# An attention stage with TensorE's work in another order, and output-projection matmuls around its last unit

### What is the reference?

```python
s = jnp.einsum('bnqhgd,bnkhd->bhgnqk', qc, kb) * (d ** -0.5)
s = s - slopes[:, :, None, None, None] * dist
s = jnp.where(valid, s, -jnp.inf)
p = jax.nn.softmax(jnp.concatenate([s, sink], -1), axis=-1)[..., :-1]
o = jnp.einsum('bhgnqk,bnkhd->bnqhgd', p, vb)
...
return jnp.concatenate([o_a, o_b], -1) @ w_o
...
h = layer_norm(ALPHA * h + mix, ln1_g[l], ln1_b[l])
```

### Which lines change?

TensorE: the strip Q0 + 1 is now fed in steps like the others (3 steps, the scores of unit 0, 17 steps); for each later unit the order is the turn of unit u, one step, the scores of unit u + 1, the weighting of unit u, 15 steps. Scores and weighting read the keys and values in place of copies of one group, and the weighting writes another bank. The first channel group of the output projection and half of the second stand ahead of the turn of unit 7, the other half between its turn and its weighting; the two products with the high part of the mix go ahead of the third in the first two row tiles. The splits of the mix (`split_mix`, `split_rest`) are put among the steps of unit 7. The residual rows are loaded in two parts, the first a quarter, and the gain and bias ahead of them, with the weights of the second column group in between. Unit 7 no longer has score tiles of its own. `W(engine, sem, n)` waits only where n is above 0.

```diff
+            if u == UNITS - 1:
+                return [BS, BO, PA[0], PA[1]][2 * r + g]
+            return [B0, B1, BS, BO][2 * r + g]
 
         def by_act(k):
             return k % 3 == 2
...
-            def o_loads(nt):
-                for kg_ in range(4):
+            def o_loads(nt, kgs=range(4)):
+                for kg_ in kgs:
                     ring_load(4 * nt + (O0 + kg_), slot(kg_),
                               w_o_v[:, 4 * kg_:4 * kg_ + 4, bass.ds(nt * S, S)], 4)
 
             o_loads(0)
+            o_loads(1, [0])
+            sp.wait_ge(at_ps, UNITS)
+            sp.dma_start(g0[:, :], ln0_g.partition_broadcast(P)).then_inc(ld_gb, 16)
+            sp.dma_start(b0[:, :], ln0_b.partition_broadcast(P)).then_inc(ld_gb, 16)
             sp.wait_ge(mix_lo, 4)
             sp.wait_ge(h_stored, 16 * TT)
...
+            sp.dma_start(r1[:, :, 0:S], h_scr_v[:, :, 0:S]).then_inc(ld_h, 16)
+            o_loads(1, [1])
+            sp.dma_start(r1[:, :, S:], h_scr_v[:, :, S:]).then_inc(ld_rest, 16)
...
                 if r == 1:
                     i.then_inc(pexp, 1)
 
             def turned(u):
                 for i in range(4):
                     act.wait_ge(pt_ps, 4 * u + (i + 1))
-                    act.activation(pT[:, i, :], [BS, BO, B0, B1][i][:, :], ACT.Copy).then_inc(pt, 1)
+                    act.activation(pT[:, i, :], turn_bank(u, *divmod(i, 2))[:, :], ACT.Copy).then_inc(pt, 1)
 
             def mixed(u):
                 act.wait_ge(at_ps, u + 1)
...
+                act.activation(mixT[:, u + HEADS, :], BS[:, :], ACT.Copy).then_inc(at_out, 1)
 
             def out_q(u, j):
 
                 act.wait_ge(strip_mm, u + (Q0 + 1))
                 act.activation(aq[j][:, :], PA[slot(j)][:, :], ACT.Copy, scale=float(HD) ** -0.5).then_inc(strip_out, 1)
 
...
-            q_hi(0, 1)
...
+            q_hi(2)
+            for u in range(UNITS - 1):
+                exps(u, 0)
+                exps(u, 1)
+                out_q(u + 1, (u + 1) % 2)
+                turned(u)
+                if u == UNITS - 2:
+                    act.wait_ge(strip_mm, STRIPS)
+                    split_mix(0)
+                q_hi(u + 3)
+                mixed(u)
+
+            def o_hi(nt, kg_):
+
+                hi(4 * nt + (O0 + 1 + kg_), kg_ % 2, 32 * nt + 16 * ((O0 + 1 + kg_) // 2 + 1))
+
+            exps(7, 0)
+            split_mix(1)
+            exps(7, 1)
+            o_hi(0, 1)
             act.wait_ge(at_out, 4)
...
+            split_mix(2)
             turned(7)
+            o_hi(0, 2)
             mixed(7)
-            for i in range(1, 3):
-                split_mix(i)
             act.wait_ge(at_out, 8)
             split_mix(3)
...
+            o_hi(0, 3)
...
@@ -1585,70 +1571,58 @@
             iteration(HEADS, last=True)
             finish(HEADS)
 
...
-            dve.wait_ge(v_tok, 2)
+            def split_rest(i):
+                dve.wait_ge(mix_hi, i + 1)
+                dve.tensor_tensor(mxl[:, 4 * i:4 * i + 4, :], mixT[:, 4 * i:4 * i + 4, :],
+                                  mxh[:, 4 * i:4 * i + 4, :].bitcast(F32), ALU.subtract).then_inc(mix_lo, 1)
+
             dve.wait_ge(ld_att, 16)
...
+            for u in range(UNITS - 1):
                 biased(u, 0)
                 biased(u, 1)
                 normed(u)
...
             biased(7, 0)
-            normed(6)
+            split_rest(0)
             biased(7, 1)
+            split_rest(1)
             normed(7)
...
-
-            dve.wait_ge(ld_h, 16)
+            split_rest(2)
+            split_rest(3)
+
+
             dve.wait_ge(ld_gb, 64)
 
             def scaled_rows(nt):
                 c = slice(nt * S, (nt + 1) * S)
+                dve.wait_ge(ld_rest if nt else ld_h, 16)
...
-            k_steps(Q0 + 1, slot(1), 0, KD)
 
             def scores(u):
-                j = u % 2
-                pe.wait_ge(at_small, u // 2 + 1)
                 pe.wait_ge(strip_out, u + (Q0 + 1))
-                if u < UNITS - 1:
-                    W(pe, at_out, u)
+                if u == 0:
+                    pe.wait_ge(v_tok, 2)
+                elif u < UNITS - 1:
+                    pe.wait_ge(pt, 4 * (u - 1) + 2)
                 for tp in range(2):
-                    if u == UNITS - 1:
-                        pe.wait_ge(sc_step, 8 * (u - 1) + (5 + 2 * tp))
                     for t in (2 * tp, 2 * tp + 1):
                         for r in range(2):
...
                             i = mm(score_bank(u, r, tp)[:, (t % 2) * 2 * P:(t % 2 + 1) * 2 * P],
-                                   aq[j][q, t * P:(t + 1) * P], kg[q, t * P:(t + 2) * P], start=True, stop=True)
+                                   aq[u % 2][q, t * P:(t + 1) * P], kdup[q, u // 2, t * P:(t + 2) * P], start=True, stop=True)
...
             def turn(u):
+                W(pe, at_out, u)
...
                 pe.wait_ge(pt, 4 * u + 4)
-                if u == UNITS - 2:
...
                     for g in ((0, 1) if t else (1,)):
...
                                    pT[:, 2 * r + g, t * P:(t + 1) * P], start=g == 0 or not t, stop=g == 1)
                 i.then_inc(at_ps, 1)
 
...
+            fed = [0]
+
+            def feed(n):
+
+                for _ in range(n):
+                    v, k = divmod(fed[0], KD)
+                    if v < UNITS - 1:
+                        k_steps(Q0 + 1 + v, slot(1 + v), k, k + 1)
+                        fed[0] += 1
+
+            feed(3)
+            scores(0)
+            feed(17)
+            for u in range(UNITS - 1):
                 turn(u)
-                feed(2)
+                feed(1)
+                scores(u + 1)
                 weigh(u)
...
+                feed(15)
+
+
+            def o_weights(nt, kg_):
+                pe.wait_ge(strip_lo, 4 * nt + (O0 + 1 + kg_))
+                return (w[slot(kg_)][:, :, :].rearrange("p (k a) n -> p k (a n)", k=4) for w in (whi, wlo))
+
+            def o_tiles(nt, kg_, ts):
+                wh, wl = o_weights(nt, kg_)
+                pe.wait_ge(mix_lo, kg_ + 1)
+                for t in ts:
+                    if kg_ == 0:
+                        W(pe, y_out, 4 * nt + (t - 3))
+                        if nt == 0:
+                            pe.wait_ge(sc_step, 8 * (UNITS - 1) + (2 * t + 1))
+                    for k in range(4):
+                        c = 4 * kg_ + k
+                        i = k_step([B0, B1, B2, BM][t][:, :], mxh[:, c, t * P:(t + 1) * P], mxl[:, c, t * P:(t + 1) * P],
+                                   wh[:, k, :], wl[:, k, :], c == 0, c == KD - 1)
+                    if kg_ == 3 and t < 3:
+                        i.then_inc(y_ps, 1)
+                if t == TT - 1:
+                    i.then_inc(strip_mm, 1)
+
+            def first_tiles(ts):
+
+                wh, wl = o_weights(0, 0)
+                pe.wait_ge(mix_hi, 1)
+                for t in ts:
+                    pe.wait_ge(pt, 4 * (UNITS - 2) + (t + 1))
+                    for k in range(4):
+                        mm([B0, B1][t][:, :], mxh[:, k, t * P:(t + 1) * P], wl[:, k, :], start=k == 0, stop=False)
+                        mm([B0, B1][t][:, :], mxh[:, k, t * P:(t + 1) * P], wh[:, k, :], start=False, stop=False)
+                pe.wait_ge(mix_lo, 1)
+                for t in ts:
+                    for k in range(4):
+                        mm([B0, B1][t][:, :], mxl[:, k, t * P:(t + 1) * P], wh[:, k, :], start=False, stop=False)
+
+            first_tiles((0, 1))
+            o_tiles(0, 0, (2, 3))
+            o_tiles(0, 1, (0, 1))
+            turn(7)
+            o_tiles(0, 1, (2, 3))
+            weigh(7)
+            for kg_ in (2, 3):
+                o_tiles(0, kg_, range(TT))
+            for nt in range(1, 4):
                 for kg_ in range(4):
...
```

More of the change, by code:

```diff
@@ L213, in build @@
         pT = at("pT", ATT + 16 * KB, [P, 4, S])
[L214 to L218, removed]
         mxh = at("mxh", HT, [P, KD, S], F32R)
@@ L400, in build @@
         o_nrm = sem("o_nrm"); o_done = sem("o_done")
-        v_T = sem("v_T"); v_tok = sem("v_tok"); at_small = sem("at_small")
+        v_T = sem("v_T"); v_tok = sem("v_tok");
         sc_ps = sem("sc_ps"); sc_step = sem("sc_step"); nmx = sem("nmx"); pexp = sem("pexp")
@@ L406, in build @@
         at_ps = sem("at_ps"); at_out = sem("at_out")
-        mix_hi = sem("mix_hi"); mix_lo = sem("mix_lo"); ld_h = sem("ld_h"); y_ps = sem("y_ps"); y_out = sem("y_out")
+        mix_hi = sem("mix_hi"); mix_lo = sem("mix_lo"); ld_h = sem("ld_h"); ld_rest = sem("ld_rest"); y_ps = sem("y_ps"); y_out = sem("y_out")
         ld_ln1 = sem("ld_ln1"); l1_step = sem("l1_step"); l1_root = sem("l1_root"); l1_inv = sem("l1_inv")
@@ L530, in build @@
         UNITS = 8
[L532 to L536, removed]
         def score_bank(u, r, tp):
@@ L541, in score_bank, with turn_bank @@
             return [B2, BM][tp]
+        def turn_bank(u, r, g):
+            if u == UNITS - 1:
+                return [BS, BO, PA[0], PA[1]][2 * r + g]
```

(139 more changed lines are left out.)

### What does the profiler show before the change?

The page is one execution under the profiler, slowest core; times in us unless marked ns, Lnnn a source line. Parts: engine busy times, 40 slices in busy tenths (PEclk is TensorE's granted clock), DMA queues, the critical chain, the costliest instruction groups (busy, mean ns, idle before and its releaser), DMA issues.

```text
span 1910.2 us, 24406 instructions
## 1 busy us (share of the span) xinstructions
PE 1810.4 (95%) x10038; PEld 1092.1 (57%) x10038; DVE 1012.4 (53%) x1666; ACT 635.7 (33%) x1052; POOL 377.5 (20%) x302
## 2 busy tenths in 40 slices
PE   6999999999999997999899999999999999999997
PEld 4778888888887776888633333333333333333332
DVE  7456655666543545433845454454545445454457
ACT  5323332343234555112323323223232322323234
POOL 0344333343334322554100000000000000000001
PEclk9999999999999998999899999999999999999998
DMA  8223222322223113525889999999999999999997
GB/s 277 76 67 85 57 59 68 88 67 67 67 75 88 45 67 132 182 97 202 317 345 427 426 427 427 426 428 426 428 427 426 428 426 426 428 425 427 426 426 332
DMA packets 147264, 503.30 MB, mean 263 GB/s; under 512 B 16680, under 2 KB 107048, under 8 KB 117840
## 3 DMA queue, kind: packets, MB, share of 16 engines
q1 hardware_dynamic: 142208, 492.67, 65.5%
q0 software_dynamic: 4944, 9.05, 1.3%
HBM read 496.84 MB, written 13.76 MB: 267 GB/s over the span
## 4 chain that ended last, share of the span: by engine, by line
PE 69%; DMA 21%; DVE 7%; ACT 2%; issue 1%; SPq 0%; POOLq 0%; DVEq 0%; POOL 0%; ACTq 0%
DMA ring<-in_w_up 21%; PE bank L2443 17%; PE bank L2019 11%; PE bank L2021 10%; PE bank L2020 10%; PE bank L2452 4%; PE bank L2416 4%; PE bank L2156 2%; PE bank L2161 1%; DVE att L1606 1%; DVE sc L1601 1%; DVE sc L1621 1%; PE bank L2472 1%; ACT sc L1073 1%; PE bank L2260 1%
## 5 line engine op out<-in xcount | busy, mean ns | idle before, releaser
L2443 PE MATMUL bank<-ring,xbT 128*64 128x512 f32 x2048 | 470.2, 602 | 36.1 <-DMA ring<-in_w_up 30.8
L774 POOL TENSOR_TENSOR wlo<-raw,whi 128x512 fp32r<-128x512 f32 x232 | 316.0, 1393 | 489.0 <-ACT whi L906 355.9
L1853 DVE TENSOR_TENSOR r<-r,bank 128x512 f32<-128x512 f32 x464 | 287.5, 682 | 179.8 <-PE bank L2416 179.8
L2443 PEld LDWEIGHTS bank<-ring,xbT 128*64 128x64 f32 x2048 | 145.8, 137 | 312.9 <-issue 311.1
L2019 PE MATMUL bank<-hTh,wlo 128*128 128x512 f32 x704 | 295.2, 419 | 0.1
L2021 PE MATMUL bank<-hTh,whi 128*128 128x512 f32 x704 | 276.2, 392 | 0.0
L2020 PE MATMUL bank<-hTl,whi 128*128 128x512 f32 x704 | 276.2, 392 | 0.0
L2452 PE MATMUL bank<-ring,hidT 128*64 128x512 f32 x976 | 216.3, 595 | 0.5 <-ACT hidT L1198 0.5
L822 POOL DMA_INDIRECT xb<-h_scr,idx_tok x32 | 33.8, 1055 | 837.9 <-PE bank L2428 828.5
L1858 DVE TENSOR_TENSOR yhl<-yw,yhl 64x512 fp32r<-64x512 f32 x120 | 82.7, 689 | 207.8 <-ACT yhl L1220 205.0
L906 ACT ACTIVATE whi<-raw 128x2048 fp32r<-128x2048 f32 x50 | 95.7, 1913 | 195.2 <-PE bank L2021 195.2
(11 more groups left out here) (365 smaller groups left out, 1996.6 us busy)
## 6 DMA issues: line engine op xcount, KB each, us to landing
ring<-in_w_down SPq DMA_DIRECT2D x61, 2048.0 KB, 24.5
ring<-in_w_gate SPq DMA_DIRECT2D x59, 2048.0 KB, 25.5
ring<-in_w_up SPq DMA_DIRECT2D x59, 2048.0 KB, 21.5
raw<-in_w_in SPq DMA_DIRECT2D x44, 1024.0 KB, 5.6
raw<-in_w_o SPq DMA_DIRECT2D x16, 1024.0 KB, 5.1
ring<-in_w_gate SPq DMA_DIRECT2D x10, 1024.0 KB, 10.7
ring<-in_w_up SPq DMA_DIRECT2D x10, 1024.0 KB, 9.9
xt<-in_x SPq DMA_DIRECT2D x4, 1024.0 KB, 8.9
```

The source lines that it names most:

```text
L774: i = pool.tensor_tensor(wlo[sl][:, part, :], raw[sl][:, :].rearrange("p (k n) -> p k n", k=KD)[:, part, :], whi[sl][:, part, :].bitcast(F ...
L1853: dve.tensor_tensor(v, v, comb_bank(q, tt)[:, :], ALU.add).then_inc(comb_done, 1)
L2443: i = mm(GU[SLOTS * h:SLOTS * (h + 1), :], xT_[:, k, :], w[:, at_ * F:(at_ + 1) * F], start=k == 0, stop=k == KD - 1)
```

### How long did it take before?

| | us |
|---|---|
| median of 3 runs | 1912.63 |
| the profiled execution, its own time | 1911.75 |
| its span in the profile | 1910.2 |
| TensorE busy, of the span | 1810.4 (95%) |
| VectorE busy | 1012.4 (53%) |
| ScalarE busy | 635.7 (33%) |
| GpSimd busy | 377.5 (20%) |

### What was expected?

TensorE was taken to bound the kernel. Seven strips and eight units, 127.3 us from 596.23, end at 723.5 against 741.54: 18.0 us less, minus 0.5 us, gives 17.5 us and 1895.1 us, range 1891.5 to 1899.5.

### Faster or slower?

New time over old: 0.9864, so faster.

The changed kernel takes 1887.62 us (median of 4, 1885.57 to 1888.78) against 1912.41 us (median of 4, 1911.44 to 1913.05): 24.8 us less, ratio 0.9864 with a 95% interval of 0.9852 to 0.9876. The profiled execution took 1888.29 us, with a span of 1886.7 us.

A forecast was written before the change was run, and what follows sets the result against it.

The forecast's parts named there:

- where the kernel is bound: Attention stage: TensorE bounds the kernel where the change acts; its work stays the same, only waiting and half clock are saved.
- the vector chain can be hidden: Attention units: 11.7 us from scores to half of the normalising fits under 10.2 us of steps plus about 4 us.
- a unit with its strip taken as 17.27 us of TensorE work: Attention beside the input projection: the 18.06 us period less a 0.79 us wait, leaving 6.38 us as a unit's own work.
- The forecast gain of 17.5 us: Attention stage: 18.0 us less up to the output projection's start, reduced by 0.5 us; the expert stage passes it on.
- the 0.5 us allowed for them: Attention stage: 0.5 us taken off the gain for tenths lost ahead of unit 6's turn and for the joints.
- The range: Whole kernel: 1891.5 to 1899.5 us around the predicted 1895.1 us.
- The other side: Output projection: pauseless TensorE gets half clock for about 45 us, adding some 22 us; slower by over 0.2% had 0.02.
- the order of the loads: Output projection: its loads and the experts' are released by its own steps; no separate size was given for their order.

### Why was the prediction right in its direction and short by 7 us?

**The main cause.** TensorE bounds the attention stage, and the change removes its pauses there and what they cost in clock, not any of its work. The kernel before had 14.4 us of named waits on TensorE between 596 and 900 us, and a granted clock of 0.60 between 720 and 730 us; the changed one has one wait of 0.41 us and a clock of 1.00. Of the waits 9.8 us lay behind the last strip, and there four rows took 5.0 us more than they do unhindered. Between the transposes of the values and the end of the output projection the changed kernel needs 297.2 us against 320.6 us, 23.4 us less, and the whole kernel 24.8 us less. Two parts carry it. With only the scores of the next unit put back behind the weighting of the current one, the kernel took 1897.24 us, 9.6 us more than the changed one. With only the last unit's transposes and weighting put back ahead of the projection matmuls, and the splits that feed those matmuls behind them, it took 1898.92 us, 11.3 us more, of which 9.85 us are two waits and 1.5 us are transposes at half clock. The two are 20.9 of the 24.8 us. They were not undone together, and the first run loses 2.0 of its 9.6 us at the last units as well, so how the last 4 us divide among the strip that now covers the first unit, the steps that now cover the seventh, and a shorter chain on VectorE was not measured.

**Right: where the kernel is bound, and that the vector chain can be hidden.** The forecast set 11.7 us from scores to the first normalised half against some 14 us of cover, and named the transposes of the seventh unit's scores (the turn of unit 6) as the one place that lacks cover. After the change this turn has the only wait of the stage, 0.41 us.

**The step that failed: a unit with its strip taken as 17.27 us of TensorE work.** That figure was the period in which TensorE did one attention unit and one strip of the projection, 18.06 us, less the one wait that the row of the transposes names, 0.79 us. Measured without waits, the period is 16.49 us. The difference of 0.78 us was charged to eight units as their own work, 6.2 us in all. It is made of three things, shown by one unit of the kernel before and by the runs. Timeline of PE and PEld (TensorE's weight loads) before, and the same transposes after:

```profile
653.89 0.39 PE L2021 MATMUL bank<-hTh,whi 128*128 128x512 f32 x1
...
655.03 2.30 PE L2248 MATMUL bank<-cst,sc 128*128 128x128 f32 x16 [0.75 <-DVE sc L1621]
656.23 0.86 PEld L2248 LDWEIGHTS bank<-cst,sc 128*128 128x128 f32 x8 [0.35 <-DVE sc L1621]
...
657.08 0.48 PE L2019 MATMUL bank<-hTh,wlo 128*128 128x512 f32 x1
```
```profile
678.99 1.91 PE L2220 MATMUL bank<-cst,sc 128*128 128x128 f32 x16
```

- The sixteen transposes are one row of 2.30 us that counts as busy, but the weight loads stop for 0.35 us in the middle of it, for the second normalised half. Unhindered the row is 1.91 us: 0.39 us of waiting sat inside a busy row.
- The bracket understates the pause. From the last matmul's start to the transposes' it is 1.14 us before and 0.23 us after, 0.91 us of pause for a named 0.75: 0.16 us.
- The old order changed the shape of the matmuls four times a unit, the new one three times. With a step put between scores and weighting, and nothing else, the period grew by 0.22 us.

The sum, 0.77 us, is the miss per unit. The forecast gain of 17.5 us allowed 127.8 us from the start of the second query strip to the end of the attention work; measured is 121.9 us (from 597.33 us to the end of the projection at 893.64 us, less the 174.4 us that the projection took before). That is 5.9 us short: the 6.2 us, less what small gaps took beyond the 0.5 us allowed for them. It is also the 23.4 us gained in the stage less the 17.5. The other 1.4 us between 17.5 and 24.8 do not come from the stage. The two profiles differ by 23.5 us over the whole span, since what they lose and gain outside the stage (the changed one reaches it 1.1 us later and spends 1.5 us less with the experts) nearly cancels; the profiled execution before was 0.7 us quicker than its median, the one after 0.7 us slower.

**The range.** It was built for scatter in the joints of a few tenths, not for an error in a number that is multiplied by eight.

**The other side did not come.** A pauseless TensorE granted only half clock in the projection would have ended at 1917 us. The clock is 1.00 in every 10 or 20 us stretch from 600 to 900 us. In these traces the clock in that part fell only with pauses: 0.60 in the kernel before between 720 and 730 us, with waits of 3.43 and 3.55 us there; 0.52 after 9.16 us of idling when the last unit's transposes were put back; and 0.50 in and after 11.54 us of idling with the loads in their old order.

**A step passed over: the order of the loads.** The prediction said only that the projection's loads are released by its own steps. With the loads alone put back in their old order the changed kernel took 1903.24 us, 15.6 us more: the second column group of the projection waits 11.5 us for its weights, behind 6 MB of residual rows, gain and bias, and goes on at half clock. So the new load order brings nothing against the kernel before, which had no wait there, but without it 15.6 of the 24.8 us are lost again.

### What carries over to other kernels?

Don't take a period less its named wait for an engine's work: sum the work from rows that no partner can pace, start to start, and look at the weight-load rows inside a long busy row for pauses that it swallows. Where a figure is multiplied by the number of rounds, its error is too, and the range must hold that. When a stage moves earlier, recount the slack of every transfer that feeds the next one: an order of loads that cost nothing can take back most of the gain.

### What did the runs show of the hardware?

A change of matmul shape cost 0.22 us. The shapes are 64 rows by 128 columns for the scores, 128 by 64 for the weighting, 128 by 128 for the steps; with one step moved between scores and weighting, four changes a unit in place of three, the period grew from 16.49 to 16.71 us. The Trainium skill, in TensorEngine Tiling (Array Packing), Key Properties, says that changing the tiling mode drains TensorE. By that rule each further change costs something, and the trace agrees, with one more change and 0.22 us more a unit.

VectorE and GpSimd held each other up when GpSimd's subtraction of weights ran beside work on VectorE with both inputs in SBUF. VectorE's biasing of the scores, whose second input is in PSUM, took 0.74 us with the subtraction beside it or not. In the kernel after, the four multiplications of the residual rows took 2.50 us with GpSimd idle; the four additions of the same size beside it took 6.87 us, and GpSimd's own four pieces 6.51 us, where they take 5.03 us alone:

```profile
752.06 2.50 DVE L1627 TENSOR_TENSOR r<-r,g 128x512 f32<-128x512 f32 x4 [5.87 <-DMA r<-h_scr]
754.48 6.87 DVE L1630 TENSOR_TENSOR r<-r,b 128x512 f32<-128x512 f32 x4
```
```profile
754.29 6.51 POOL L772 TENSOR_TENSOR wlo<-raw,whi 128x512 fp32r<-128x512 f32 x4 [5.69 <-ACT whi L904]
```

The Trainium skill, in SBUF — State Buffer, Who interferes with whom, says that a VectorE instruction with two SBUF inputs contends with a GpSimd instruction that reads SBUF, by an exclusive lock held for a whole instruction. The trace agrees that both get longer. In these rows it cost nothing, because TensorE waited for neither; in the kernel before, where TensorE waited for VectorE in every unit, a small VectorE step of the same chain took 0.48 to 0.61 us beside GpSimd and 0.23 us without it.
